# Half a weight unit in a place of its own, two more divided units, and another order of work ahead of the second mixer

### What does this kernel compute?

```python
def first_block(x, ...):
    for layer in range(2):
        h = rmsnorm(x, pre_norm[layer])
        y = even_mixer(h, ...) if layer % 2 == 0 else odd_mixer(h, ...)   # attention + SSM, or pooling
        x = x + rmsnorm(y, post_norm[layer])
    return x

def s5_ssm(u, a_re, a_im, log_dt, b_re, b_im, c_re, c_im, d_skip, glu_w, glu_b):   # inside even_mixer
    lam_bar = exp(lam * dt)
    b_bar = ((lam_bar - 1.0) / lam)[..., None] * b_mat
    states = associative_scan(combine, (lam_bar, einsum(u, b_bar)))
    y = gelu(real(einsum(states, c_mat)) + d_skip * u)
    return y * sigmoid(y @ glu_w + glu_b)

def expert_choice_ffn(xn, w_router, w_gate, w_up, w_down):      # 16 experts, 32 tokens each, FF 1024
    affinity = softmax(xn @ w_router)
    gate, idx = top_k(swapaxes(affinity, 1, 2), 32)
    xe = xn[idx]
    hid = silu(xe @ w_gate) * (xe @ w_up)
    ye = (hid @ w_down) * gate
    return zeros.at[idx].add(ye)

def second_block(x, ...):
    h = x
    for layer in range(2):
        h = h + hybrid_mixer(rms_norm(h, norm1_g[layer]), ...)
        h = h + expert_choice_ffn(rms_norm(h, norm2_g[layer]), ...)
    return rms_norm(h, final_norm_g)
```

### Which lines change?

Four things change. Half of the expert unit number 10 (expert 1, first unit of down) gets a place of its own, `row_half`, which contains the norms' row and the small SSM values, and SyncE issues its load after the second expert unit of a layer. Units 1 and 2 are divided as well, and the work of ScalarE, VectorE and the SSM steps on TensorE is put in another order. Ahead of the second layer's mixer, VectorE scales both halves of the second tile before it makes the low part of the next unit, and ScalarE makes the rounded copies of the rows. The first of the two output units of a mixer waits for two of its four chunks at first, and for the others after two chunks of work. The diff is cut; the SSM preparation of VectorE that only moves is left out.

```diff
@@ -53,6 +53,8 @@
 
 ONCE = WHEEL
 HEAD_E = 2
+
+HALVED = 10
...
@@ -142,8 +144,8 @@
 
 
 
-SSM_STEPS = {1: "U", 2: "G0 G1 G2 G3", 3: "G4 G5 G6 G7", 4: "V0 V1", 6: "T0 T1", 7: "T2 T3", 10: "V2", 11: "Y0", 12: "V3",
-             14: "Y1", 17: "Y2", 19: "Y3", 21: "R"}
+SSM_STEPS = {1: "U", 5: "G0 G1 G2 G3", 6: "G4 G5 G6 G7", 7: "V0 V1", 10: "T0 T1", 11: "T2 T3", 13: "V2", 15: "V3", 17: "Y0",
+             19: "Y1", 20: "Y2", 22: "Y3", 23: "R"}
 
 PAIR_STEPS = {0: "S0", 3: "T0 S1", 4: "O0", 5: "T1 S2", 6: "O1", 7: "T2 S3", 8: "O2", 9: "T3 S4", 10: "O3", 12: "T4 S5", 13: "O4",
...
 
         x = sb("x", [P, NT, D])
-        row = sb("row", [P, D])
+
+        row_half = sb("row_half", [P, SLOT // 2])
+        row = row_half[:, 0:D]
...
         cmat = xs[:, 1, :].rearrange("p (f t m) -> p f t m", f=2, t=SSM_TILES)
         within = [xs[:, 1, P * t:P * t + P] for t in range(8)] + [area(16896 + P * t, "p (n) -> p n", n=P) for t in range(8)]
-        small = sb("small", [P, 16, 16])
...
 
         WHOLE = (FIRST2[1],)
-        SPLIT = [u for u in range(3, len(units)) if units[u] and u not in WHOLE]
+        SPLIT = [u for u in range(1, len(units)) if units[u] and u not in WHOLE]
 
...
@@ -615,6 +621,10 @@
                         sp.wait_ge(*((unit_done, OUT2[l] + 1), (rp_ps, RH * (l + 1)), (ho_ps, l + 1), (lg_ps, l + 1))[s - RING])
                     else:
                         sp.wait_ge(unit_done, free_at(place[u]))
+                    if turn is None and j == HALVED:
+                        src = down[e, :, 1, :, :].rearrange("p b n -> p (b n)")
+                        sp.dma_start(slot_mem(s)[:, SLOT // 2:SLOT], src).then_inc(landed[s], 16)
+                        return
                     j = j % 6
                     if j < 4:
                         src = halves[j % 2][bass.ds(e, 1), :, 4 * (j // 2):4 * (j // 2) + 4, :]
@@ -639,6 +649,9 @@
                 for j in range(6 * (HEAD_E + TURN_E)):
                     if j not in (2, 3):
                         load_moe(j // 6, j)
+                    if j == 1:
+                        sp.wait_ge(rot_done, 8 * (l + 1))
+                        sp.dma_start(row_half[:], down[HALVED // 6, :, 0, :, :].rearrange("p b n -> p (b n)")).then_inc(half_in, 16)
                 with sp.Fori(1, TURNS) as turn:
                     for j in range(6 * HEAD_E, 6 * (HEAD_E + TURN_E)):
                         load_moe(turn * TURN_E + j // 6, j, turn)
                                         ALU.mult).then_inc(wsel_sb, 1)
             gp.wait_ge(rot_done, n_rot)
+            gp.wait_ge(unit_done, MOE[1] + HALVED + 1)
             gp.dma_start(row[:], a["final_norm_g_2"].rearrange("(o n) -> o n", o=1).partition_broadcast(P)).then_inc(row_in, 16)
 
...
@@ -798,12 +812,11 @@
             act.dma_start(raw_masks, a["pair_masks"]).then_inc(masks_in, 16)
             for l in range(2):
                 act.dma_start(wr[:, l], a["w_router_2"][l].rearrange("(k p) e -> p k e", p=P)).then_inc(router_in, 16)
+            act.wait_ge(xT_ready, 4)
+            s.activation(x0_hi, xT[:], ACT.Copy).then_inc(x_hi_done, 1)
             for k in range(2):
                 act.wait_ge(bmat_ps, 1)
                 s.activation(bmat[:, 8 * k:8 * k + 8].rearrange("p t f m -> p (t f m)"), WB[k][:], ACT.Copy).then_inc(bmat_sb, 1)
-
-            act.wait_ge(xT_ready, 4)
-            s.activation(x0_hi, xT[:], ACT.Copy).then_inc(x_hi_done, 1)
 
             def sincos(c):
 
@@ -860,6 +873,8 @@
                 k = slice(4 * half, 4 * half + 4)
                 s.activation(slot_of(u, True)[0][:, k], slot_of(u)[:, k], ACT.Copy).then_inc((hi_half, hi_done)[half], 1)
 
+            high_part(1)
+            high_part(2)
             act.wait_ge(unit_done, 1)
             s.activation(u_steps, DP[0][:].rearrange("p z (c b i) -> p (z c) i b", c=2, i=SL), ACT.Copy).then_inc(dense_out, 1)
             for j in range(4):
@@ -870,20 +885,20 @@
             act.wait_ge(masks_set, 1)
             tok_out(1, q_tok, 0, HD ** -0.5)
             high_part(4)
+            tok_out(2, q_tok, 512, HD ** -0.5)
             for c in range(4):
                 sincos(c)
-            tok_out(2, q_tok, 512, HD ** -0.5)
-            gelu(0)
             high_part(5)
             act.wait_ge(drive_ps, 4)
             tok_out(3, k_tok, 0)
+            high_part(6)
+            gelu(0)
+            tok_out(4, k_tok, 512)
             gelu(1)
+            high_part(7)
             gelu(2)
-            tok_out(4, k_tok, 512)
-            high_part(6)
             gelu(3)
             tok_out(5, v_tok, 0)
-            high_part(7)
             for i in range(SL):
                 tokens_out(i)
             tok_out(6, v_tok, 512)
@@ -946,6 +961,12 @@
                 u = FIRST2[l]
                 if l:
                     high_part(u + 1)
+                    for i in range(NT):
+                        for half in range(2):
+                            c = slice(4 * half, 4 * half + 4)
+                            act.wait_ge(full_ready, 2 * i + half + 1)
+                            s.activation(xT_r[:, c, i * P:(i + 1) * P], xs[:].rearrange("p i (c s) -> p c i s", c=DC)[:, c, i, :],
+                                         ACT.Copy).then_inc(full_hi, 1)
                 high_part(u + 2)
                 tok_out(u, rq_tok, 0, d=0)
                 high_part(u + 3)
...
@@ -1252,25 +1222,86 @@
-            own.settle()
             dve.wait_ge(x_hi_done, 1)
             tt(x0_lo, xT[:].rearrange("p c (i s) -> p c i s", i=NT),
                x0_hi.bitcast(F32).rearrange("p c (i s) -> p c i s", i=NT), ALU.subtract).then_inc(x_lo_done, 1)
+            dve.wait_ge(bmat_sb, 2)
+            z = bmat.rearrange("p t f m -> p f t m")
+            for i in reversed(range(SL)):
+                times(z, sm(3), sm(4))
+                z = pair(B_AT + 32 * i)
+                own.go(tt(z[:, 0], by_re[:, 0], by_im[:, 1], ALU.subtract))
+                own.link(tt(z[:, 1], by_re[:, 1], by_im[:, 0], ALU.add))
+                if i in (1, 2):
+                    low_part(3 - i)
...
             low_part(3)
-            dve.wait_ge(skip_in, 16 * SL)
-            for t in range(SSM_TILES):
...
+            def whole_block(t):
+
+                if t == 0:
+                    dve.wait_ge(skip_in, 16 * SL)
                 dve.wait_ge(within_ps, t // 4 + 1)
                 stt(within[t], ident, skip[:, 4 * (t % 4) + t // 4:4 * (t % 4) + t // 4 + 1], WB[2 + t // 4 % 2][:, P * (t % 4):P * (t % 4) + P], ALU.mult,
                     ALU.add).then_inc(within_sb, 1)
 
+            low_part(4)
+            for t in range(8):
+                whole_block(t)
...
+            own.n += 1
+            own.settle()
             states(0)
-            low_part(4)
+            low_part(5)
             states(1)
-            low_part(5)
+            for t in range(8, SSM_TILES):
+                whole_block(t)
+            low_part(6)
             states(2)
             states(3)
-            for u in (6, 7, 8):
-                low_part(u)
+            low_part(7)
+            low_part(8)
             dve.wait_ge(yg_hi_done, 1)
...
@@ -1557,21 +1588,20 @@
                     for i in range(NT):
                         dve.wait_ge(x_ready, 8 + 2 * i)
                         normalise(i)
-                        if i:
-                            low_part(FIRST2[1] + 1)
                         for half in range(2):
                             count["xt"] += 1
                             dve.wait_ge(xt_ps, count["xt"])
                             c = slice(4 * half, 4 * half + 4)
                             tt(rows_of(c, i), WB[2 * i + half][:].rearrange("p (c s) -> p c s", c=4),
                                vc("n1_1")[:, c].unsqueeze(2).to_broadcast([P, 4, P]), ALU.mult).then_inc(full_ready, 1)
+                    low_part(FIRST2[1] + 1)
                     dve.wait_ge(full_ready, 4)
                     for i in range(NT):
                         for half in range(2):
                             c = slice(4 * half, 4 * half + 4)
-                            hi = xT_r[:, c, i * P:(i + 1) * P]
-                            own.link(v.tensor_copy(hi, rows_of(c, i)))
-                            tt(x_lo2[:, c, i, :], rows_of(c, i), hi.bitcast(F32), ALU.subtract).then_inc(xT_ready, 1)
+                            dve.wait_ge(full_hi, 2 * i + half + 1)
+                            tt(x_lo2[:, c, i, :], rows_of(c, i), xT_r[:, c, i * P:(i + 1) * P].bitcast(F32),
+                               ALU.subtract).then_inc(xT_ready, 1)
                 else:
                     dve.wait_ge(x_ready, 16)
             dve.wait_ge(row_in, 48)
@@ -1659,7 +1689,7 @@
                                   act_T[:, k, :], start=k == 0, stop=k == nk - 1)
                 last.then_inc(unit_done, 1)
 
-            def rows_unit(u, act_T, first, last_unit, slots=(), late=(), tiles=(0, 1)):
```

(88 more changed lines are left out.)

### What does the profiler show before the change?

How to read it: one execution, slowest core, us unless ns; L and a number is a source line. 1 busy time by engine, 2 the same in 40 slices (tenths; PEclk the granted TensorE clock), 3 DMA queues, 4 the chain that set the end, 5 groups by cost and what they waited for, 6 DMA issues and landing times.

```text
span 1676.5 us, 28206 instructions
## 1 busy us (share of the span) xinstructions
PE 1318.9 (79%) x12512; PEld 918.4 (55%) x12512; DVE 552.2 (33%) x812; ACT 444.4 (27%) x575; POOL 124.9 (7%) x152
## 2 busy tenths in 40 slices
PE   7999999999999986666566666999987656566564
PEld 5688877998889843323222223788843323222232
DVE  7764676355575520000000001485520000000001
ACT  4326645443564311101001011455211101001011
POOL 0130000000304000000000000304000000000000
PEclk9999999999999999888989888999989888989888
DMA  9134343464444799999999999334799999999997
GB/s 332 36 117 147 143 149 139 172 221 155 151 151 178 308 401 424 426 427 424 428 424 427 427 426 406 120 142 185 310 389 424 426 427 425 428 425 428 426 425 309
DMA packets 87071, 516.56 MB, mean 308 GB/s; under 512 B 6480, under 2 KB 6608, under 8 KB 54480
## 3 DMA queue, kind: packets, MB, share of 16 engines
q1 hardware_dynamic: 83488, 509.20, 74.9%
q0 software_dynamic: 992, 3.42, 0.5%
q10 hardware_dynamic: 2512, 2.75, 0.5%
HBM read 514.30 MB, written 1.05 MB: 307 GB/s over the span
## 4 chain that ended last, share of the span: by engine, by line
DMA 45%; PE 43%; DVE 7%; issue 2%; ACT 2%; SPq 1%; DVEq 0%; ACTq 0%
DMA board<-in_w_down 14%; DMA board<-in_w_gate 12%; PE dense L1605 8%; PE dense L1607 8%; PE dense L1606 8%; DMA ring<-in_w_gate 7%; DMA ring<-in_w_up 5%; PE bank L2153 4%; DMA board<-in_w_up 4%; DMA ring<-in_w_in 2%; PE dense L1622 2%; PE bank L2180 2%; DVE board L1413 1%; PE dense L1658 1%; DMA ring<-in_even_w_in 1%
## 5 line engine op out<-in xcount | busy, mean ns | idle before, releaser
L2153 PE MATMUL bank<-ring,board 128*32 128x256 f32 x2624 | 198.9, 457 | 149.3 <-DMA ring<-in_w_up 87.9
L2153 PEld LDWEIGHTS bank<-ring,board 128*32 128x32 f32 x2624 | 91.9, 126 | 247.6 <-DMA ring<-in_w_up 105.9
L1250 DVE TENSOR_TENSOR ring_parts<-ring,ring_parts 128x4096 fp32r<-128x4096 f32 (+1 forms) x42 | 175.4, 4179 | 116.3 <-ACT ring_parts L853 116.2
L1037 ACT ACTIVATE board<-bank 128x256 f32<-128x256 f32 x32 | 12.3, 385 | 746.1 <-PE bank L2153 746.1
L1520 DVE TENSOR_TENSOR board<-board,bank 128x256 f32<-128x256 f32 x32 | 13.5, 421 | 569.3 <-ACT board L1037 569.3
L853 ACT ACTIVATE ring_parts<-ring 128x4096 fp32r<-128x4096 f32 (+1 forms) x46 | 157.9, 3436 | 101.7 <-DMA ring<-in_w_in 41.6
L2153 PE MATMUL bank<-board 128*32 128x256 f32 x1472 | 115.6, 472 | 69.9 <-DMA board<-in_w_up 44.9
L1605 PE MATMUL dense<-board_parts,ring_parts 128*128 128x256 f32 x528 | 152.2, 288 | 0.0
L1607 PE MATMUL dense<-board_parts,ring_parts 128*128 128x256 f32 x528 | 149.4, 283 | 0.0
L1605 PE MATMUL dense<-ring_parts,board_parts 128*128 128x512 f32 x320 | 128.6, 402 | 2.2 <-DVE board_parts L1453 2.2
L2153 PEld LDWEIGHTS bank<-board 128*32 128x32 f32 x1472 | 52.3, 131 | 132.5 <-DMA board<-in_w_up 57.2
(11 more groups left out here) (338 smaller groups left out, 2025.5 us busy)
## 6 DMA issues: line engine op xcount, KB each, us to landing
ring<-in_w_gate SPq DMA_DIRECT2D x42, 2048.0 KB, 41.1
ring<-in_w_down SPq DMA_DIRECT2D x42, 2048.0 KB, 41.0
ring<-in_w_up SPq DMA_DIRECT2D x40, 2048.0 KB, 40.9
board<-in_w_up SPq DMA_DIRECT2D x24, 2048.0 KB, 40.1
board<-in_w_gate SPq DMA_DIRECT2D x22, 2048.0 KB, 40.7
board<-in_w_down SPq DMA_DIRECT2D x20, 2048.0 KB, 40.6
ring<-in_w_in SPq DMA_DIRECT2D x18, 2048.0 KB, 7.9
ring<-in_even_w_in SPq DMA_DIRECT2D x10, 2048.0 KB, 9.2
```

Source lines behind the costliest of these rows:

```text
L1250: tt(lo, slot_of(u), hi.bitcast(F32), ALU.subtract).then_inc(lo_done, 1)
L2153: last = mm(WB[0][32 * q:32 * q + 32, 256 * (j % 2):256 * (j % 2) + 256], xeT[:, 4 * (j // 2) + k, :], w[:, k * D + 256 * q:k * D + 256 * ...
```

### How fast was the old version?

| what | value |
|---|---|
| median of three runs | 1677.45 us |
| the profiled execution's own time | 1678.38 us |
| its span in the trace | 1676.5 us |
| mean granted TensorE clock | 0.931 |
| PE busy | 1318.9 us (79%) |
| VectorE (DVE) busy | 552.2 us (33%) |
| ScalarE (ACT) busy | 444.4 us (27%) |
| DMA, mean over the span | 308 GB/s |
| chain that ended last | DMA 45%, PE 43%, DVE 7%, issue 2%, ACT 2% |

### What was expected?

TensorE was taken to bound the first 150 us, loads the experts, VectorE the second mixer. Terms 6 + 4.7 + 3 + 1 = 14.7 us; somewhat less was likeliest, giving 1664 us, between 1657 and 1671.

### Did it help?

The edit hardly moved the run time (-0.45%).

The changed kernel takes 1668.98 us (median of five runs, 1666.83 to 1671.77) against 1677.45 us before (five runs beside it, 1674.22 to 1679.15). The ratio is 0.9955, with a 95% interval of 0.9944 to 0.9966: 8.5 us less. The profiled execution has a span of 1666.1 us and the same mean granted clock as before, 0.931.

A forecast was written before the change was run, and what follows sets the result against it.

The forecast's parts named there:

- the opening: First 150 us, units 1 and 2 divided: 5.6 us of TensorE work goes; 6 us counted with short waits falling away.
- the term for the second mixer: Second mixer, at 1055.17: with the rows first, TensorE's wait of 3.03 us behind a low part goes; 3 us.
- The half unit: Experts: one MB more fetched while loads idle at 600 and 1230, all behind bound by loads; 2.2 + 2.5 = 4.7 us.
- the step that no new wait would eat it: Opening: despite two added low parts of 4.42 us on VectorE, unit 3 begins at about 62 us, low part ready about 54.
- The output units that start on half their chunks: Output units of the mixers: starting on half their chunks gives about 0.5 us each, 1 us in all.
- The way to a slower end: TensorE stands for all added VectorE work in the opening (about 11 us) and a late half unit: some 1681 us; slower, 0.03.

### Why was the prediction right in its total and wrong in its parts?

The time forecast was 1664 us, in a range of 1657 to 1671. Measured were 1668.98 us: 8.5 us faster, where the sum of the forecast's terms was 14.7. The time lies in the range although the largest term, the opening, came to nothing; that is owed to a range 14 us wide and to the term for the second mixer, which was too small.

The main cause of the gain is two of the four parts. The half unit of the experts in a place of its own took 5.2 us off when it was put into the kernel before alone (1671.68 against 1676.87 us). Scaling the second mixer's rows ahead of the low part took 4.7 us off alone (1672.16 us). With the two divided units and their new order taken out of the change, the kernel took 1669.2 us against 1677.38 of before, a ratio of 0.9951 (0.9939 to 0.9963), where the whole change has 0.9955 (0.9944 to 0.9966). So no gain of the opening shows in the change, and one over some 2 us is ruled out. Alone it cost 3.3 us (1680.2 us).

- The half unit, forecast 4.7 us, measured 5.2 us alone: right in size, and wrong in the place. The forecast put the extra MB into the idle time of the loads at 600 and 1230, while TensorE works off the first experts. The trace after still has that gap: 336 GB/s at 600 to 610, 332 before. What was filled is the gap ahead of it, at 570 to 580, where the loads wait for an output unit to be done: 315 and 321 GB/s before, 423 and 403 after. The same holds in the second layer, with 203 GB/s at 1200 to 1205 before and 390 at 1195 to 1200 after. The gain came out right because one more MB ahead of a stretch that is bound by the loads was worth its transfer, 2.5 us for each layer, in a gap that the forecast had not looked at.
- The opening, forecast 6 us: the step that failed. The 5.6 us of TensorE work did go: the eight quarters of units 1 and 2 took about 28 us before and 22.4 us after. What failed is the step that no new wait would eat it. The forecast said that VectorE has 8.8 us more work and is busy for nearly all of 40 to 60, and then argued that the low part of unit 3 would be ready in time. It was, at 54.7 us. The forecast did not follow the order further. VectorE makes the low part of unit 5 (4.42 us) just ahead of the two instructions that read the second drive of the SSM states (the input of their scan, which TensorE makes in four groups), and TensorE stands 2.43 us for them at 93.8. With the opening alone in the kernel, moving those two instructions ahead took the wait away, and the ratio to before fell from 1.0017 to 0.9989, by 4.7 us (the intervals allow 2 to 7). What can make this more than the wait is the clock: in the trace of the opening alone the granted clock fell to 0.87 and 0.79 behind it, and the work there took 3.3 us longer. How much of the 4.7 us that is, is not shown.
- A second loss of the opening was not seen either. A whole unit 1 starts when unit 0 is done. A divided one can't start before its low part is ready, at 31.8 to 32.7 us in the four traces that have it. Where unit 0 was done at 32.6, that cost nothing; where it was done at 29.3, TensorE stood 2.80 us, and the first quarter of the unit took 4.56 us in place of 3.0, in a stretch with a mean clock of 0.83. So from the end of unit 0 to the end of unit 6 TensorE needed 105.1 to 105.4 us in the four traces without the new opening, and 102.7, 104.5, 105.6 and 105.6 us in the four with it: a mean gain of 0.6 us, where 6 were forecast.
- The second mixer, forecast 3 us, measured 4.7 us: the mechanism was right, the term too small. The wait of 3.03 us was counted, the clock behind it was not. Before, the granted clock of 1050 to 1060 is 0.83, and the sixteen records behind the wait take 8.74 us. With the rows first it is 1.00 and sixteen records take 6.98 us. The Trainium skill states the rule, in "TensorE: Matmul & The Clock Gate", section "HAM oscillation — how this bites in real kernels": when TensorE waits long enough for its input, the work behind the wait starts at the throttled clock. The traces agree in this place, with 0.83 in all four kernels with the wait, which lasts 2.73 to 3.64 us, and 1.00 in all four without it. In the opening of the changed kernel a wait of 2.43 us was followed by 1.00. By the mean of 0.83, part of that stretch ran at the lower of the two levels, 1.2 GHz, and the rest at 2.4.
- The output units that start on half their chunks, forecast 1 us: no gain in the trace. The wait of 1.10 us at their start is gone, and one of 1.29 us stands behind it, for the rows that VectorE makes after a low part of 4.42 us. VectorE sets the pace there, not the start of the unit. This part was not run alone. But in the trace of the change without its opening, which has it, the kernel is level with before behind the first pair of these units (within 0.1 us), and its lead of 6.1 us is the same ahead of the second pair and behind it.
- The way to a slower end, that TensorE stands for the added work of VectorE in the opening, is what the opening alone did, with its 1680.2 us. In the whole change the half unit and the second mixer's rows outweigh it.

How often the clock falls behind the wait at 93.8 stays open. It fell in one of the two traces that have the wait. The opening alone stood 3.3 us above before in the median, and its one profiled execution, 1678.59 us, 1.7 us above. What makes up the rest of the 3.3 us is open: whether the other executions had more waits at the start of unit 1 or more falls of the clock was not seen. The two gains alone add up to 9.9 us and the kernel that has both, without the opening, is 8.2 us faster than before; the intervals don't tell these apart.

### What carries over to other kernels?

Price a wait of TensorE by its length and by what the work behind it takes at the clock that it then gets: here a wait of 3.0 us was worth 4.7. When an engine that is nearly always busy is given more work, follow its program order to every instruction that another engine waits for, and not only to the first one; put the short instructions that release the busy engine ahead of the long one. Ahead of a stretch that is bound by its loads, room for one more MB was worth that MB's transfer, since a gap in front of the stretch was left to fetch it in. Work taken off TensorE gains little where TensorE then needs a new input of another engine and comes to it early: here at most 0.7 of the 5.6 us in the two traces in which it did.

### What did the runs show of the hardware that was not expected?

- One trace is no measure of an opening. Unit 0 was done at 29.3, 30.0, 30.2, 32.4, 32.6, 32.8, 33.0 and 33.7 us in eight kernels of which several have the same work up to there. In the three early ones TensorE began the unit at 15.1 to 15.3 us and shows 36 to 39 records of matmuls between 16 and 24 us; in the five others it began at 16.7 to 17.1 and shows 20 to 26.
- The loads of the changed kernel lost 1.5 us once. Its units of the experts come every 4.9 us, and one at 996.59 took 6.4 us, at 437 and 429 GB/s of traffic. Before has such a place at 1610. What moved there instead is not known.
- The granted clock falls at a few places of these traces (near 250, 420 and 590 to 600) that all have waits of TensorE of 1.1 to 2.7 us in them, but not at all of them in each trace: at 250 in four of eight.
